# Hybrid decoder trunk with PEER retrieval on one core: retrieval tables in PSUM, earlier routing groups, sparse dots moved, VectorE taking half of the low parts

## The chip, the core and the metric

One core of a Trainium2 chip runs one program. The metric is the device time of one execution in microseconds. Engines: TensorE (PE, with its weight loads PEld), VectorE (DVE), ScalarE (ACT), GpSimd (POOL), and SyncE (SP), which here only issues DMAs.

## The reference

One layer of a decoder over 272 prompt tokens (16 of them learned meta tokens) and 32 sample tokens: a gated recurrence and a state-space model side by side, a layer norm, then the part that the change touches, PEER:

```
q = x @ w_q                                  # per head: two halves of 128
s = q . keys                                 # 128 keys per half
s1,i1 = top_k(s[half 0],16);  s2,i2 = top_k(s[half 1],16)
cand = s1[:,None] + s2[None,:];  sc,ci = top_k(cand,16)
e = i1[ci // 16]*128 + i2[ci % 16]           # 16 experts per head, of 16384
g = softmax(sc)
a = gelu(sum_d u_tab[e] * x)
y = sum over heads and k of g * a * v_tab[e]
x = layer_norm(2**0.25 * x + y)
```

All arithmetic is fp32 to within the accuracy of split products (below).

## The kernel before, in words

The first quarter (to about 230 us) is the recurrence, the state-space model and the first layer norm; the change leaves it alone. Then comes one stream of 272 blocks of 128x1024 words (512 KB each), loaded by SyncE into a ring of four buffers `raw`: 16 blocks of `w_q` (Q blocks), 128 of the table u (U blocks) and 128 of the table v (V blocks). Instead of fetching chosen rows for the prompt tokens, the kernel multiplies the whole tables and keeps what the routing chose.

Each block is split into a high part (ScalarE, line 1056, 128x512, two per block) and a low part (raw minus high, two per block), because TensorE multiplies in a shorter format and three products make up for it. In the Q and U blocks and the first two V blocks GpSimd makes the low parts (line 1949); in the V blocks VectorE does (line 1820). The tile `parts` holds four half blocks, so the high part of block b+2 can start when TensorE has used that half of block b. The semaphores hi_ready and lo_ready count the parts in the order of the stream.

A U block is 24 matmuls (line 890) of 240 columns: the products of 128 rows of u with 240 of the 256 prompt tokens (UD). For a plain U block ScalarE writes gelu of them to the tile `store` (line 1210). Meanwhile VectorE runs the retrieval: nine calls of `retrieve` (top-16 of the scores, the sums of candidates, top-16 of these, and the look-up of their keys), each over 128 rows: for four pairs of heads (g) two token tiles (t) each, and one call for the samples after the fourth. Its tiles tk_val, tk_idxf, tk_ab, tk_abf, tk_cand, tk_eq lie in SBUF. When all nine are done VectorE subtracts the largest (line 1712), ScalarE takes the exponential (line 1220, in its stream behind the third gelu of round EXP_ROUND, that is behind U block 50) and VectorE normalises. SyncE, at the same place of its own stream, issues eight small transfers to x_more and then, when the keys are known, eight to idx_more; VectorE turns these into rows to fetch (lines 1728, 1729).

From U block G_FIRST = 56 on, each of 64 blocks comes with a group of four prompt tokens. VectorE makes one-hot matrices of their keys (`hots`, lines 1743 and 1744, with the iota operand in PSUM), TensorE multiplies them to routing weights in PSUM (line 962), ScalarE copies those for the later blocks into `store` (line 1240), VectorE multiplies them into the earlier blocks (`apply`, line 1762) and gates the block before (`gate_block`, line 1751). The last eight U blocks, 120 to 127, have no group, only `gate_block`.

The last 16 prompt tokens (NM) and the 32 samples (NG) are handled by fetching rows: 48 fetches (FETCHES) of 128 rows by indirect DMA from GpSimd (`fetch_u`, line 1957), each followed by a dot product on VectorE (`dot`, line 1769, 128x1024) that counts up the semaphore dotted. Two buffers u_got alternate, so a fetch waits for the dot two before it. 24 dots lie in the groups, three in every eight; 24 in the V blocks, three in every five from V block 2. When the 48 are done, GpSimd fetches the v rows (line 1987).

A V block is 12 matmuls of 512 columns (line 996) with the weights w_hi (ScalarE) and w_lo (VectorE, line 1796). Layer norm and output follow.

Every engine runs its own stream in order; what is waited for is written out by hand as semaphore counts. A wait stops everything behind it on that engine. The dots with their fetches, as they stand before:

```
for b in range(G_FIRST, NK + 2):
    low_part(U_ROUND + b // 4, 2 * (b % 4))
    low_part(U_ROUND + b // 4, 2 * (b % 4) + 1)
    if b - G_FIRST - 1 in U_DOTS:
        fetch_u(U_DOTS[b - G_FIRST - 1] + 2)
```

Of the kernel before, what the change touches and what calls it, by code (L numbers as in the profile page):

```python
# [55 lines left out]
U_TURNS = (0, 3, 5)  # L56
V_TURNS = (0, 2, 4)
# [25 lines left out]
def trunk(nc, x_prompt, x_sample, meta, state, cols_in, s5bc, rows_in, masks_in, consts_in,  # L83
# [3 lines left out]
    with ctx:  # L87
        ARENA = 16512

        def at(name, first, shape, dt=F32):  # L90

            return nc.alloc_sbuf_tensor_at(name, shape, dt, offset=ARENA + 4 * first)

        def sem(name):
            return ctx.enter_context(nc.semaphore(name))
# [104 lines left out]
        u_got = [at(f"u_got{k}", 36864 + 1024 * k, [P, D]) for k in range(2)]  # L200
# [99 lines left out]
        def evacuated(eng, *name):  # L300
            eng.wait_ge(ps_read[J[name] % 8], J[name] // 8 + 1)
# [82 lines left out]
        u_row = [sem(f"u_row{k}") for k in range(2)]  # L384
        keys_known = sem("keys_known")
        more_moved = sem("more_moved")
        rows_more = sem("rows_more")
# [908 lines left out]
        def _(dve):  # L1296
# [357 lines left out]
                            last = V.match_replace(s, v[:, k], s, LOWEST)  # L1654
                    link(last)

            def retrieve(src, weights, keys):
# [3 lines left out]
                V.tensor_copy(tk_idxf[:, :, :], tk_idx[:, :, :])  # L1661
                link(V.tensor_tensor(tk_cand[:, :, :, :],
                                     v[:, :, 0, :].unsqueeze(3).broadcast_to([P, 2, TOPK, TOPK]),
                                     v[:, :, 1, :].unsqueeze(2).broadcast_to([P, 2, TOPK, TOPK]), ALU.add))
# [3 lines left out]
                V.tensor_scalar(tk_ab[:, 0, :, :], tk_ci[:, :, :], 4, None, ALU.logical_shift_right)  # L1668
                link(V.tensor_scalar(tk_ab[:, 1, :, :], tk_ci[:, :, :], 15, None, ALU.bitwise_and))
                link(V.tensor_copy(tk_abf[:, :, :, :], tk_ab[:, :, :, :]))  # L1670
                keys_of = tk_idxf[:, :, :].rearrange("p (h c) k -> p h c k", c=2)
                for c in range(2):
                    e = tk_eq[:, c, :, :, :].rearrange("p h k a -> p (h k) a")
                    last = V.tensor_tensor(
                        e, tk_abf[:, c, :, :].rearrange("p h k -> p (h k)").unsqueeze(2).broadcast_to([P, 32, TOPK]),
                        iota[:, 0:TOPK].unsqueeze(1).broadcast_to([P, 32, TOPK]), ALU.is_equal)
                link(last)
                for c in range(2):
                    e = tk_eq[:, c, :, :, :]
                    last = V.tensor_tensor(e, e, keys_of[:, :, c, :].unsqueeze(2).broadcast_to([P, 2, TOPK, TOPK]),  # L1680
                                           ALU.mult)
                link(last)
                for c in range(2):
                    link(V.reduce_sum(keys[:, c, :], tk_eq[:, c, :, :, :].rearrange("p h k a -> p (h k) a"), AX))

            def prompt_group(g):
                for t in range(2):
                    evacuated(dve, "sc", g, t)
                    retrieve(scores[:, t, 4 * g:4 * g + 4, :], tk_sc[:, PH * t + 2 * g:PH * t + 2 * g + 2, :],
                             idx_f[:, t, 0:2, 32 * g:32 * g + 32])  # L1690
# [5 lines left out]
            retrieve(scores_s, tk_sc[:, 2 * PH:2 * PH + 2, :], key_s)  # L1696


            for c in range(2):
# [65 lines left out]
            def dot(j):  # L1765

                x, a = (x_m, a_m[:, j:j + 1]) if j < NM else (x_s, a_s[:, j - NM:j - NM + 1])
                dve.wait_ge(u_row[j % 2], 16 * (j // 2 + 1))
                V.tensor_tensor_reduce(u_got[j % 2][:, :], u_got[j % 2][:, :], x[:, :], 1.0, 0.0,  # L1769
                                       ALU.mult, ALU.add, accum_out=a).then_inc(dotted, 1)  # L1770

            dve.wait_ge(res_moved, 16 * 8)
# [1 line left out]
            for g in range(GROUPS):  # L1774
# [14 lines left out]
                if g in U_DOTS:  # L1789
                    dot(U_DOTS[g])  # L1790
# [76 lines left out]
        def _(pool):  # L1867
# [79 lines left out]
            def low_part(i, q):  # L1947
                pool.wait_ge(hi_ready, 8 * i + (q + 1))
                G.tensor_tensor(parts[:, q % 4, 1, :], raw[:, (q // 2 + 2) % 4, (q % 2) * 512:(q % 2 + 1) * 512],  # L1949
                                parts[:, q % 4, 0, :].bitcast(F32), ALU.subtract).then_inc(lo_ready, 1)  # L1950

            def fetch_u(j):

                row = row_m[:, j:j + 1] if j < NM else row_u[:, 0, j - NM:j - NM + 1]
                if j >= 2:
                    pool.wait_ge(dotted, j - 1)
                G.indirect_dma_start(u_got[j % 2][:, :], None, u_rows,  # L1957
                                     bass.IndirectOffsetOnAxis(ap=row, axis=0)
                                     ).then_inc(u_row[j % 2], 16)
# [108 lines left out]
```

## Time and profile before

| | us |
|---|---|
| median of three runs | 1071.32 |
| lowest and highest run | 1070.95, 1074.23 |
| profiled execution, its own time | 1073.95 |
| profiled execution, span from first to last instruction | 1072.2 |
| TensorE busy in the span | 1034.3 (96%) |
| VectorE busy | 875.4 (82%) |
| GpSimd busy | 568.8 (53%) |
| ScalarE busy | 518.7 (48%) |

The rows below come from that one execution; times in them are us from the start of its span unless marked ns. U block 0 begins on TensorE at about 288 us, the groups at 452, the last eight U blocks at 685, the V blocks at 706. A row in brackets such as [5.79 <-DVE tk_sc L1712] gives how long the engine had been idle before the instruction and what released it.

### The profile page before, as it was taken

What the parts mean: (1) busy time and instruction counts of PE and PEld (TensorE: products, weight loads), DVE (VectorE), ACT (ScalarE), POOL (GpSimd) and SP (SyncE); (2) the same over time, 40 slices, a digit from 0 to 9 for tenths busy, and PEclk for the clock granted to TensorE, in tenths of its full rate; (3) what the DMA queues carried; (4) which work ended last, traced back from release to release, by engine and by line L of the source; (5) the groups of instructions that cost most, each with busy time, mean ns of one, the idle gap of its engine ahead of it and who ended that gap; (6) DMA issues with size and microseconds to landing.
All of it is one profiled execution on the core that took longest, in us unless ns stands there. A gap on an engine that the chain in (4) does not pass through costs nothing.

```text
span 1072.2 us, 21226 instructions
## 1 busy us (share of the span) xinstructions
PE 1034.3 (96%) x6898; PEld 899.0 (84%) x6898; DVE 875.4 (82%) x2031; ACT 518.7 (48%) x1098; POOL 568.8 (53%) x559
## 2 busy tenths in 40 slices
PE   6999989999999999899999999999899999999996
PEld 5785685479999999899999999987778888888885
DVE  6916878628999999899999999467787788888776
ACT  3241135125555555455555454555455555555563
POOL 4992431136699999787877886952122122211000
PEclk9999999999999999899999999999999999999999
DMA  7440725253455555566666665678988888888652
GB/s 270 104 156 1 231 83 158 79 182 133 145 169 190 190 191 194 186 214 208 196 202 200 203 199 181 207 239 285 333 296 280 298 291 293 291 286 288 215 191 86
DMA packets 76739, 218.30 MB, mean 204 GB/s; under 512 B 11840, under 2 KB 21184, under 8 KB 76560
## 3 DMA queue, kind: packets, MB, share of 16 engines
q1 hardware_dynamic: 64736, 175.61, 47.4%
q0 software_dynamic: 11520, 41.95, 13.9%
q8 instruction: 22, 0.36, 0.1%
q14 instruction: 29, 0.24, 0.1%
q10 hardware_dynamic: 432, 0.14, 0.1%
HBM read 211.15 MB, written 4.73 MB: 201 GB/s over the span
## 4 chain that ended last, share of the span: by engine, by line
PE 57%; POOL 15%; issue 15%; DVE 7%; DMA 4%; ACT 1%; SPq 0%; POOLq 0%; DVEq 0%; ACTq 0%
PE bank L996 26%; PE bank L890 22%; POOL parts L1949 8%; PE bank L962 5%; DMA u_got<-in_u_rows,row_u 2%; DMA raw<-in_blocks 1%; PE bank L1023 1%; PE bank L737 1%; DVE u_got L1769 1%; DVE parts L1820 1%; DMA x_tok<-in_x_prompt 1%; PE bank L756 1%; PE bank L669 1%; POOL c_pow L1887 1%; POOL pool_tmp L418 1%
## 5 line engine op out<-in xcount | busy, mean ns | idle before, releaser
L1056 ACT ACTIVATE parts<-raw 128x512 fp32r<-128x512 f32 x532 | 335.4, 632 | 361.8 <-PE bank L890 215.3
L1949 POOL TENSOR_TENSOR parts<-raw,parts 128x512 fp32r<-128x512 f32 x292 | 383.1, 1340 | 91.3 <-ACT parts L1056 89.6
L890 PE MATMUL bank<-xw,parts 128*128 128x240 f32 (+1 forms) x3456 | 417.8, 280 | 6.3 <-POOL parts L1949 5.1
L890 PEld LDWEIGHTS bank<-xw,parts 128*128 128x128 f32 x3456 | 404.3, 191 | 8.8 <-issue 7.4
L996 PE MATMUL bank<-parts,w_hi 128*128 128x512 f32 x992 | 307.2, 391 | 5.0 <-DVE w_lo L1796 5.0
L996 PEld LDWEIGHTS bank<-parts,w_hi 128*128 128x128 f32 x992 | 186.4, 188 | 46.4 <-DVE parts L1820 7.9
L1820 DVE TENSOR_TENSOR parts<-raw,parts 128x512 fp32r<-128x512 f32 x248 | 166.3, 689 | 63.7 <-ACT parts L1056 61.6
L996 PE MATMUL bank<-parts,w_lo 128*128 128x512 f32 x496 | 193.5, 390 | 0.0
L1987 POOL DMA_INDIRECT v_got<-in_blocks,row_u x32 | 36.0, 1125 | 140.2 <-DVE acc_s L1813 116.3
L996 PEld LDWEIGHTS bank<-parts,w_lo 128*128 128x128 f32 x496 | 93.4, 188 | 19.5
L1744 DVE TENSOR_SCALAR hot_g<-bank,idx_t 128x128 f32<-128x128 f32 x256 | 101.2, 395 | 0.0
L1957 POOL DMA_INDIRECT u_got<-in_u_rows,row_u x32 | 34.6, 1080 | 101.5 <-DVE a_s L1769 98.8
L1743 DVE TENSOR_SCALAR hot<-bank,idx_t 128x128 f32<-128x128 f32 x256 | 85.9, 336 | 0.1
L962 PE MATMUL bank<-hot_g,hot 128*128 128x128 f32 x512 | 67.9, 275 | 1.4 <-DVE hot_g L1744 1.4
L962 PEld LDWEIGHTS bank<-hot_g,hot 128*128 128x128 f32 x512 | 62.2, 192 | 1.7 <-DVE hot_g L1744 1.6
L1796 DVE TENSOR_TENSOR w_lo<-store,w_hi 128x256 fp32r<-128x256 f32 x126 | 54.2, 431 | 0.0
L659 PE MATMUL bank<-x_t,w_ring 128*128 128x304 f32 x192 | 49.4, 419 | 0.9 <-DVE x_t L484 0.9
L1259 ACT ACTIVATE w_hi<-store 128x256 fp32r (+1 forms) x120 | 48.3, 402 | 0.0
L659 PEld LDWEIGHTS bank<-x_t,w_ring 128*128 128x128 f32 x192 | 36.4, 190 | 13.6 <-issue 1.1
L1769 DVE CUSTOM_DVE_ANT_0 u_got<-u_got,x_samples 128x1024 f32<-128x1024 f32 x32 | 40.5, 1265 | 6.8 <-DMA u_got<-in_u_rows,row_u 6.8
L1751 DVE TENSOR_TENSOR store<-store,bank 128x240 f32<-128x240 f32 (+30 forms) x72 | 20.9, 290 | 24.3 <-ACT bank L1234 24.1
L1813 DVE SCALAR_TENSOR_TENSOR acc_s<-v_got,c_s,acc_s 128x1024 f32<-128x1024 f32 x31 | 39.6, 1278 | 0.0
(341 smaller groups left out, 1081.4 us busy)
## 6 DMA issues: line engine op xcount, KB each, us to landing
raw<-in_blocks SPq DMA_DIRECT2D x272, 512.0 KB, 3.4
w_ring<-in_w_in SPq DMA_DIRECT2D x5, 2048.0 KB, 8.9
w_ring<-in_w_out SPq DMA_DIRECT2D x2, 2048.0 KB, 8.1
s_samp<-in_state SPq DMA_DIRECT2D x8, 256.0 KB, 5.5
rows_ln<-in_rows SPq DMA_DIRECT2D x4, 512.0 KB, 7.0
out_hg_sample<-s_samp SPq DMA_DIRECT2D x8, 256.0 KB, 4.1
wglu<-in_w_glu SPq DMA_DIRECT2D x1, 1024.0 KB, 5.6
rows_emb<-in_rows SPq DMA_DIRECT2D x2, 512.0 KB, 4.7
```

Of the source, the lines that this page charges most:

```text
L659: last = mm(b[:, 0:NT], w[:, c, m * P:(m + 1) * P], x_t[:, c, :], start=c == 0, stop=c == DC - 1)
L890: last = mm(b[:, 0:cols], w[:, a, :], xw[:, x, c, 0:cols], start=(c == 0 and (a, x) == (0, 0)), stop=(c == DC - 1 and a == 1))
L962: last = mm(bank[6 + turn][:, u * P:(u + 1) * P], hot1[:, turn, u, :], hot_g[:, turn, u, :], start=True, stop=True)
L996: last = mm(bank[4 + 2 * t + half][:, :], w[:, s, t * P:(t + 1) * P], parts[:, 2 * s + half, a, :], start=first and k == 0, stop=False, sk ...
L1056: A(parts[:, q % 4, 0, :], raw[:, (s + 2) % 4, (q % 2) * 512:(q % 2 + 1) * 512], ACT.Copy).then_inc(hi_ready, 1)
L1259: A(w_hi[:, s % 2, :], store[:, bass.ds(4 * i + s, 1), :].squeeze(1), ACT.Copy).then_inc(whi_ready, 1)
L1743: V.tensor_scalar(hot1[:, g % 2, u, :], iota_ps, idx_t[:, 0, n:n + 1], None, ALU.is_equal)
L1744: last = V.tensor_scalar(hot_g[:, g % 2, u, :], iota_ps, idx_t[:, 1, n:n + 1], idx_t[:, 2, n:n + 1], ALU.is_equal, ALU.mult)
L1769: V.tensor_tensor_reduce(u_got[j % 2][:, :], u_got[j % 2][:, :], x[:, :], 1.0, 0.0, ALU.mult, ALU.add, accum_out=a).then_inc(dotted, 1)
L1796: V.tensor_tensor(v_weights(b, 1), store[:, b, :], v_weights(b, 0).bitcast(F32), ALU.subtract).then_inc(wlo_ready, 1)
L1820: V.tensor_tensor(v_parts(n, half, 1), raw[:, (n + 2) % 4, half * 512:half * 512 + 512], v_parts(n, half, 0).bitcast(F32), ALU.subtract).t ...
L1949: G.tensor_tensor(parts[:, q % 4, 1, :], raw[:, (q // 2 + 2) % 4, (q % 2) * 512:(q % 2 + 1) * 512], parts[:, q % 4, 0, :].bitcast(F32), AL ...
```

## The change

- EXP_ROUND is U_ROUND + 10 in place of 12: the exponential, and SyncE's sixteen small transfers, stand behind U block 42 in place of 50. G_FIRST is 48 in place of 56: groups come with blocks 48 to 111, and 16 U blocks (112 to 127) follow without a group.
- In the last six calls of `retrieve` the tables of values, float indices and both forms of the candidate numbers lie in PSUM bank 5; the values are copied there by one more instruction, so that the sums of candidates, the comparisons and the products have one operand in SBUF and one in PSUM.
- The 48 dots lie elsewhere: 20 in the groups, one in three; 14 in blocks 112 to 125, one in each; 14 in the V blocks, one in three from V block 2. From the 21st on they use three buffers u_got in place of two.
- In blocks 113 to 127 (`vector_low`) VectorE makes the second low part, behind the gate of the block two before and ahead of that block's dot. GpSimd's first low part there waits for its turn in the count lo_ready.
- GpSimd issues a fetch one block later than before behind its dot (b - 2 in place of b - 1).

```diff
-EXP_ROUND = U_ROUND + 12
-G_FIRST = 56
+EXP_ROUND = U_ROUND + 10
+G_FIRST = 48
...
-U_DOTS = {8 * (j // 3) + U_TURNS[j % 3]: j for j in range(24)}
-V_DOTS = {2 + 5 * ((j - 24) // 3) + V_TURNS[j % 3]: j for j in range(24, FETCHES)}
+GROUP_DOTS = 20
+TAIL_FIRST = G_FIRST + GROUPS
+U_DOTS = {G_FIRST + 3 * j: j for j in range(GROUP_DOTS)}
+TAIL_DOTS = {b: GROUP_DOTS + b - TAIL_FIRST for b in range(TAIL_FIRST, NK - 2)}
+V_FIRST = GROUP_DOTS + len(TAIL_DOTS)
+V_DOTS = {2 + 3 * (j - V_FIRST): j for j in range(V_FIRST, FETCHES)}
+def slot(j):
+    return j % 2 if j < GROUP_DOTS else j % 3
+SLOT_USES = {j: sum(slot(k) == slot(j) for k in range(j + 1)) for j in range(FETCHES)}
+SLOT_BEFORE = {j: max([k for k in range(j) if slot(k) == slot(j)], default=None) for j in range(FETCHES)}
+def vector_low(b):
+    return TAIL_FIRST < b < NK
...
+                val, idxf, ab, abf = psum_tk if in_psum else (tk_val, tk_idxf, tk_ab, tk_abf)
...
+                if in_psum:
+                    link(V.tensor_copy(val[:, :, :], tk_val[:, :, :]))
...
     # VectorE, blocks without a group
-            for b in range(G_FIRST + GROUPS - 1, NK - 2):
+            for b in range(TAIL_FIRST - 1, NK - 2):
                 gate_block(b, UD)
+                if vector_low(b + 2):
+                    i, q = U_ROUND + (b + 2) // 4, 2 * ((b + 2) % 4) + 1
+                    dve.wait_ge(hi_ready, 8 * i + q + 1)
+                    dve.wait_ge(lo_ready, 8 * i + q)
+                    V.tensor_tensor(parts[:, q % 4, 1, :], raw[:, (q // 2 + 2) % 4, 512:1024],
+                                    parts[:, q % 4, 0, :].bitcast(F32), ALU.subtract).then_inc(lo_ready, 1)
+                if b in TAIL_DOTS:
+                    dot(TAIL_DOTS[b])
...
     # GpSimd
-                if j >= 2:
-                    pool.wait_ge(dotted, j - 1)
+                if SLOT_BEFORE[j] is not None:
+                    pool.wait_ge(dotted, SLOT_BEFORE[j] + 1)
+                elif slot(j) == 2:
+                    pool.wait_ge(spread_full, 1)
...
             for b in range(G_FIRST, NK + 2):
-                low_part(U_ROUND + b // 4, 2 * (b % 4))
-                low_part(U_ROUND + b // 4, 2 * (b % 4) + 1)
-                if b - G_FIRST - 1 in U_DOTS:
-                    fetch_u(U_DOTS[b - G_FIRST - 1] + 2)
-            pool.wait_ge(rows_known, 1)
-            for j in range(len(U_DOTS) + 2, FETCHES):
+                low_part(U_ROUND + b // 4, 2 * (b % 4), turn=vector_low(b - 1))
+                if not vector_low(b):
+                    low_part(U_ROUND + b // 4, 2 * (b % 4) + 1)
+                if b - 2 in U_DOTS and U_DOTS[b - 2] + 2 < GROUP_DOTS:
+                    fetch_u(U_DOTS[b - 2] + 2)
+                if b == TAIL_FIRST - 1:
+                    pool.wait_ge(rows_known, 1)
+                    for j in range(GROUP_DOTS, GROUP_DOTS + 2):
+                        fetch_u(j)
+                if b - 2 in TAIL_DOTS:
+                    fetch_u(TAIL_DOTS[b - 2] + 3)
+                if b - 1 == TAIL_FIRST:
+                    fetch_u(GROUP_DOTS + 2)
+            for j in range(V_FIRST + 3, FETCHES):
                 fetch_u(j)
```

## Rows read from the trace of the kernel before

**Rows 1.** Costliest groups: busy us, mean ns of one, idle before.

```profile
L890 PE MATMUL bank<-xw,parts 128*128 128x240 f32 (+1 forms) x3456 | 417.8, 280 | 6.3 <-POOL parts L1949 5.1
```

**Rows 2.** Timeline (start us, us, instruction) of ScalarE and VectorE, U blocks.

```profile
299.83 0.35 ACT L1210 ACTIVATE store<-bank 128x240 f32<-128x240 f32 x1
...
430.47 0.63 ACT L1056 ACTIVATE parts<-raw 128x512 fp32r<-128x512 f32 x1 [0.66 <-PE bank L890]
431.01 0.35 ACT L1210 ACTIVATE store<-bank 128x240 f32<-128x240 f32 x1
...
687.99 0.40 DVE L1751 TENSOR_TENSOR store<-store,bank 128x240 f32<-128x240 f32 x1 [2.29 <-ACT bank L1234]
690.68 0.41 DVE L1751 TENSOR_TENSOR store<-store,bank 128x240 f32<-128x240 f32 x1 [2.29 <-ACT bank L1234]
```

**Rows 3.** Timeline at the exponential; windows (stretch, busy by engine, clock, DMA).

```profile
438.45 0.44 ACT L1220 ACTIVATE tk_sc<-tk_sc 128x288 f32<-128x288 f32 x1 [5.79 <-DVE tk_sc L1712]
...
440.90 5.45 PE L890 MATMUL bank<-xw,parts 128*128 128x240 f32 x24 [5.08 <-POOL parts L1949]
...
440.90:446.70 5.80, 5.80 (x27) 5.80 (x28) 3.32 (x5) 2.95 (x7) 4.88 (x4) 0.50 0.44 150
```

**Rows 4.** Windows, VectorE alone: the third retrieval; the last six, summed.

```profile
281.48:297.38 15.90, 15.32 (x59) 1.00 0.40 133
...
sum 134.76, DVE 131.30; mean DVE 65.65
```

**Rows 5.** Timeline of VectorE: candidate sums twice; a product with PSUM.

```profile
286.94 0.69 DVE L1662 TENSOR_TENSOR tk_cand<-tk_val 128x512 f32<-128x512 f32 x1
...
424.21 1.82 DVE L1662 TENSOR_TENSOR tk_cand<-tk_val 128x512 f32<-128x512 f32 x1
...
462.11 0.38 DVE L1762 TENSOR_TENSOR store<-store,bank 128x232 f32<-128x232 f32 x1
```

**Rows 6.** Timeline of SyncE, VectorE and TensorE ahead of the first group.

```profile
431.67 3.57 SPq L584 DMA_DIRECT2D x_more<-out_y_prompt  x8
...
437.69 5.12 SPq L587 DMA_DIRECT2D idx_more<-idx_f  x8
...
444.03 0.73 DVE L1728 SCALAR_TENSOR_TENSOR rowf_more<-idx_more 128x16 f32<-128x16 f32 x1 [1.74 <-DMA idx_more<-idx_f]
...
446.14 1.09 PE L951 MATMUL bank<-ident,idx_f 128*128 128x128 f32 x6
...
450.85 0.34 DVE L1743 TENSOR_SCALAR hot<-bank,idx_t 128x128 f32<-128x128 f32 x1
```

**Rows 7.** Durations by line (ns min/median/max); timeline from a dot to GpSimd.

```profile
L1769 DVE CUSTOM_DVE_ANT_0 u_got<-u_got,x_samples x32: 1209/1219/2209, 608.6 to 824.1; 128x1024 f32<-128x1024 f32 x32
...
L1957 POOL DMA_INDIRECT u_got<-in_u_rows,row_more x16: 937/959/1165, 448.5 to 581.6; - x16
...
L1820 DVE TENSOR_TENSOR parts<-raw,parts x210: 681/692/694, 708.1 to 1000.0; 128x512 fp32r<-128x512 f32 x105
...
457.04 0.08 DVE L1769 DVE_READ_ACCUMULATOR2_ANT a_more<- 128x1 f32 x1
...
457.39 0.96 POOL L1957 DMA_INDIRECT u_got<-in_u_rows,row_more  x1 [1.37 <-DVE a_more L1769]
...
458.35 7.52 POOL L1949 TENSOR_TENSOR parts<-raw,parts 128x512 fp32r<-128x512 f32 x6
```

**Rows 8.** Waits between 700 and 830 (total, times, longest); two windows.

```profile
ACT parts L1056 <- DMA raw<-in_blocks: 5.1, 1, 5.1
...
DVE u_got L1769 <- DMA u_got<-in_u_rows,row_u: 6.8, 5, 1.9
PE bank L996 <- DVE w_lo L1796: 5.0, 4, 2.8
...
650.00:675.00 25.00, 23.62 (x211) 23.43 (x210) 24.96 (x71) 12.40 (x32) 17.35 (x15) 1.00 0.53 170
...
764.14:767.55 3.41, 2.86 (x7) 2.28 (x8) 3.10 (x7) 0.94 (x3) 0.04 (x1) 0.50 0.93 336
```

More of the change, by code:

```diff
@@ L199, in trunk @@
         x_s = at("x_samples", 35840, [P, D])
-        u_got = [at(f"u_got{k}", 36864 + 1024 * k, [P, D]) for k in range(2)]
+        u_got = [at(f"u_got{k}", 36864 + 1024 * k, [P, D]) for k in range(3)]
         v_got = [at(f"v_got{k}", 36864 + 1024 * k, [P, D]) for k in range(3)] + [at("v_got3", 43264, [P, D])]
@@ L204, in trunk @@
         iota_ps = bank[4][:, 384:512]
+        psum_tk = (bank[5][:, 0:64].rearrange("p (m k) -> p m k", k=TOPK),
+                   bank[5][:, 64:128].rearrange("p (m k) -> p m k", k=TOPK),
+                   bank[5][:, 128:192].bitcast(U32).rearrange("p (c h k) -> p c h k", c=2, k=TOPK),
+                   bank[5][:, 192:256].rearrange("p (c h k) -> p c h k", c=2, k=TOPK))
         rows_ln2 = at("rows_ln2", 0, [P, 2, D])
@@ L383, in trunk @@
         rows_known = sem("rows_known")
-        u_row = [sem(f"u_row{k}") for k in range(2)]
+        u_row = [sem(f"u_row{k}") for k in range(3)]
         keys_known = sem("keys_known")
@@ L1655, in top16, with retrieve @@
                     link(last)
-            def retrieve(src, weights, keys):
+            def retrieve(src, weights, keys, in_psum):
                 top16(P, [(src[:, m, :], tk_val[:, m, :], tk_idx[:, m, :]) for m in range(4)])
+                val, idxf, ab, abf = psum_tk if in_psum else (tk_val, tk_idxf, tk_ab, tk_abf)
                 v = tk_val[:, :, :].rearrange("p (h c) k -> p h c k", c=2)
-                V.tensor_copy(tk_idxf[:, :, :], tk_idx[:, :, :])
+                v_other = val[:, :, :].rearrange("p (h c) k -> p h c k", c=2)
+                V.tensor_copy(idxf[:, :, :], tk_idx[:, :, :])
+                if in_psum:
+                    link(V.tensor_copy(val[:, :, :], tk_val[:, :, :]))
                 link(V.tensor_tensor(tk_cand[:, :, :, :],
                                      v[:, :, 0, :].unsqueeze(3).broadcast_to([P, 2, TOPK, TOPK]),
-                                     v[:, :, 1, :].unsqueeze(2).broadcast_to([P, 2, TOPK, TOPK]), ALU.add))
+                                     v_other[:, :, 1, :].unsqueeze(2).broadcast_to([P, 2, TOPK, TOPK]), ALU.add))
                 top16(P, [(tk_cand[:, h, :, :].rearrange("p a b -> p (a b)"), weights[:, h, :],
                            tk_ci[:, h, :]) for h in range(2)])
[L1668 to L1671, printed above, removed]
+                V.tensor_scalar(ab[:, 0, :, :], tk_ci[:, :, :], 4, None, ALU.logical_shift_right)
+                link(V.tensor_scalar(ab[:, 1, :, :], tk_ci[:, :, :], 15, None, ALU.bitwise_and))
+                link(V.tensor_copy(abf[:, :, :, :], ab[:, :, :, :]))
+                keys_of = idxf[:, :, :].rearrange("p (h c) k -> p h c k", c=2)
                 for c in range(2):
@@ L1674, in retrieve @@
                     last = V.tensor_tensor(
-                        e, tk_abf[:, c, :, :].rearrange("p h k -> p (h k)").unsqueeze(2).broadcast_to([P, 32, TOPK]),
+                        e, abf[:, c, :, :].rearrange("p h k -> p (h k)").unsqueeze(2).broadcast_to([P, 32, TOPK]),
                         iota[:, 0:TOPK].unsqueeze(1).broadcast_to([P, 32, TOPK]), ALU.is_equal)
@@ L1688, in prompt_group @@
                     evacuated(dve, "sc", g, t)
+                    if (g, t) == (1, 1):
+                        dve.wait_ge(ps_read[5], max(j for j in range(len(JOBS)) if j % 8 == 5) // 8 + 1)
                     retrieve(scores[:, t, 4 * g:4 * g + 4, :], tk_sc[:, PH * t + 2 * g:PH * t + 2 * g + 2, :],
-                             idx_f[:, t, 0:2, 32 * g:32 * g + 32])
+                             idx_f[:, t, 0:2, 32 * g:32 * g + 32], (g, t) >= (1, 1))
             prompt_group(0)
@@ L1695, in _ @@
                 evacuated(dve, "sc", g, 2)
-            retrieve(scores_s, tk_sc[:, 2 * PH:2 * PH + 2, :], key_s)
+            retrieve(scores_s, tk_sc[:, 2 * PH:2 * PH + 2, :], key_s, True)
             for c in range(2):
@@ L1767, in dot @@
                 x, a = (x_m, a_m[:, j:j + 1]) if j < NM else (x_s, a_s[:, j - NM:j - NM + 1])
-                dve.wait_ge(u_row[j % 2], 16 * (j // 2 + 1))
-                V.tensor_tensor_reduce(u_got[j % 2][:, :], u_got[j % 2][:, :], x[:, :], 1.0, 0.0,
+                dve.wait_ge(u_row[slot(j)], 16 * SLOT_USES[j])
+                V.tensor_tensor_reduce(u_got[slot(j)][:, :], u_got[slot(j)][:, :], x[:, :], 1.0, 0.0,
                                        ALU.mult, ALU.add, accum_out=a).then_inc(dotted, 1)
@@ L1788, in _ @@
                     apply(g)
-                if g in U_DOTS:
-                    dot(U_DOTS[g])
-            for b in range(G_FIRST + GROUPS - 1, NK - 2):
+                if G_FIRST + g in U_DOTS:
+                    dot(U_DOTS[G_FIRST + g])
+            for b in range(TAIL_FIRST - 1, NK - 2):
                 gate_block(b, UD)
+                if vector_low(b + 2):
[6 more added lines that the diff above has]
+                    dot(TAIL_DOTS[b])
             def w_low(b):
@@ L1945, in _, with low_part @@
             last.then_inc(s0_scaled, 1)
-            def low_part(i, q):
+            def low_part(i, q, turn=False):
                 pool.wait_ge(hi_ready, 8 * i + (q + 1))
+                if turn:
+                    pool.wait_ge(lo_ready, 8 * i + q)
                 G.tensor_tensor(parts[:, q % 4, 1, :], raw[:, (q // 2 + 2) % 4, (q % 2) * 512:(q % 2 + 1) * 512],
```

6 lines of the change are left out of this document (2 added, 4 removed).

## The prediction

> **What bounds the kernel now.** I began at the row of TensorE's first-matrix products in the table of costliest groups: 3456 matmuls, the largest piece of work, with only 6.3 us of idle time ahead of them [rows 1]. So in this half of the kernel TensorE is nearly never without work, and everything else is hidden behind it. The timeline of the last plain blocks shows the pace: VectorE's gate products follow each other at 687.99 and 690.68, so a block takes 2.69 us, with VectorE waiting 2.29 of them for TensorE's result [rows 2]. What can be won is therefore only where TensorE waits, where its clock is halved, or where its pace is above 2.69. I looked for those in turn. ScalarE's softmax exponential waits 5.79 us for VectorE's retrieval, TensorE then stands 5.08 us, and the 5.80 us behind it run at a granted clock of 0.50 [rows 3]. Between 700 and 830 us the waits view shows TensorE waiting 5.0 us in four places, the longest 2.8 [rows 8], and there too a stretch at 0.50. That is all there is to win, some 17 us; a change that makes TensorE wait anywhere else can lose more.
>
> **The change, part by part.**
>
> Exponential eight blocks earlier, retrieval through PSUM. ScalarE reaches the exponential 8 x 2.69 = 21.5 us earlier, and 1.3 us more if the plain blocks run at their floor. Its wait was 5.79, so retrieval must end 28.6 us earlier or the wait grows. Retrieval is VectorE's own time: the third of the nine, which happened to meet little of GpSimd, took 15.90 us; the six that the change moves into PSUM took 134.76 together [rows 4]. The difference is GpSimd: the same addition of 512 elements takes 0.69 us when it begins ahead of a low part, and 1.82 when GpSimd is already at one [rows 5]. With one operand in PSUM this does not show: the 232-element product of store with a PSUM bank took 0.38 us inside a stretch of six unbroken GpSimd low parts [rows 5, 7]. So I put each of the six at 15.9 plus 0.3 for the added copy and PSUM's own cost: 97 us instead of 134.8, 37.6 us saved against the 28.6 needed. The exponential's wait goes: 5.08 us of standing, and 5.80 us at half clock worth 2.9: **-8.0**. If only three quarters of the saving came, 28.2, the wait would be just about gone too.
>
> Plain blocks. From 299.83 to 431.01 there are 48 blocks: 131.18 us, 2.73 each, 1.9 us above the floor [rows 2]. What delays them are the operations that hold GpSimd up, which the PSUM operands mostly remove: **-1.5** (bounds 0 and -1.9).
>
> Groups start at block 48. The SyncE queue issues the eight x_more transfers (3.57 us) and then the eight idx_more ones; before, it waited between them for the keys, and VectorE took the result up at 444.03, 6.34 us after the first of the eight [rows 6]. Now the keys are there early, so counted from the first x_more issue, VectorE goes on at 3.6 + 6.3 = 9.9. From there to the end of the first routing matrices it was 6.9 us (450.85), of which up to 3.2, to the end of the transposes at 447.23, were partly waiting; so they are ready at 13.7 to 16.8 [rows 6]. TensorE wants them when five more blocks and the transposes are done: 5 x 2.69 + 1.1, less the 1.2 us by which the first x_more issue (431.67) lags TensorE's end of block 50 (430.47, where ScalarE's waiting high part is let go [rows 2]), 13.3. Late by 0.4 to 3.5; I take **+2.3**, since two small casts stand in that stretch. Raw transfers queued behind the sixteen issues are late by less than this and hidden in it. Group blocks themselves stay as they are: their dots fall from 3 in 8 to 1 in 3, and VectorE has not been what TensorE waits for, except 1.38 us in the stretch from 650 to 675 (23.62 busy of 25) [rows 8], which I leave at 0 (bounds 0 and -1.4).
>
> The last U blocks, 112 to 127. This is where I expect the change to lose. Three orders are now tied together. GpSimd makes the first low part of block b, then waits for the dot that VectorE runs at b-2, then issues the next fetch, then makes the first low part of b+1. VectorE, ahead of that dot, makes the second low part of the same block b, which waits for GpSimd's first. So the ring first low part, second low part, dot, fetch, next first low part is run once per block, and none of its pieces can overlap another. By the rows [rows 7]: low part on GpSimd 1.25 (six in 7.52), low part on VectorE 0.69, dot 1.22 and its accumulator read 0.08, hand-over to GpSimd 0.27 (457.12 to 457.39), fetch 0.96, after which the next low part starts at once (458.35). The sum is 4.47 us; the hand-over from GpSimd to VectorE is not in the trace and I bound it by 0 and 0.27, taken as swallowed by the 0.05 us overlaps of back-to-back instructions. TensorE needs 2.69 per block, so each turn costs 1.78. The first turn starts from TensorE: ScalarE's high part and gelu end 0.89 us after TensorE's end of the block (430.47 to 431.36) and the gate takes 0.41 [rows 2], then 0.69 + 1.30 + 0.27 + 0.96 + 1.25, in all 5.8, where TensorE wants block 115 after 2 x 2.69 = 5.38: 0.4 late. Thirteen more turns follow, to block 128, the first V block: 0.4 + 13 x 1.78 = **+23.5** (bounds 19 with dots and fetches at their shortest and the first turn hidden, 28 with the hand-over and a fetch of 1.17, the longest of its row). GpSimd's saved half, 1.25 us per block, buys nothing, because it was hidden: before, two low parts fitted in 2.69.
>
> A rule that bears on this stretch: the Trainium skill, SBUF — State Buffer, section "SBUF: two separate sides", says that a VectorE instruction with two SBUF inputs and a GpSimd instruction that reads SBUF take one shared port pair in turn, the loser blocking fully. This case's trace agrees, as the dot shows with 1.22 us at its usual and 2.21 at its longest [rows 7]. By that rule alone, without the ring, the block would cost the three pieces that use the pair, which is the second rival below; with the ring they already follow one another, so the sum stays.
>
> V blocks. 14 dots at one in three blocks with three buffers replace 24 at three in five with two. VectorE waited 6.8 us for fetched rows there, TensorE 5.0 us in all [rows 8]. The three short ones, 5.0 - 2.8 = 2.2, go. The 2.8 one follows ScalarE's 5.1 us wait for a raw block, in a burst that the change leaves (residual and layer-norm rows), with two fetches in place of three: 0.52 MB at the 336 GB/s of that stretch is 1.5 us off the wait, and the 3.41 us at clock 0.50, worth 1.7, should not come. **-5.4** (bounds -3 and -6.7).
>
> **Sum.** -8.0 - 1.5 + 2.3 + 23.5 - 5.4 = +10.9 us. The profiled execution took 1073.95 us (1072.2 span and 1.75 around it): 1084.9 on that scale. It lies 2.6 above the median of the three runs, 1071.32, so in medians I predict 1082.
>
> **Rivals.**
> 1. The ring does not bind, faster: if the fetch's wait finds the dot done, the tail stays at 2.69 and all other terms remain: 1071.3 - 12.6 = 1058.7. It decides at 12.6 / 14 = 0.9 us per block, that is where the ring is under 3.6 us. For it: GpSimd has only 2.2 us of work per block there (low part and fetch) and VectorE 2.4 (gate, low part, dot). Against it: the order of the waits, in which I find no free step.
> 2. Port pair alone, faster: 1.25 + 0.69 + 1.22 = 3.16 us per block, 0.47 over, 14 blocks, +6.6: 1065.3. For it: dots that meet a low part take up to 2.21 us. Against it: the ring is longer by dot-to-fetch and fetch. The Trainium skill's rule on the port pair, cited above, would give this time.
> 3. The clock falls in the tail, slower yet: TensorE would be busy 2.69 of 4.47 us. At half clock a block takes 5.38 and TensorE itself sets the pace: 14 x 2.69 - 23.5 = 14 us more, 1096. For it: half clock followed stands of 5.08 and 2.8 us. Against it: it did not follow the 1.38 us stand, where the clock stayed 1.00 [rows 8], and the stands here are 1.78.
> 4. PSUM operands do not help: the exponential waits 5.79 + 22.8 = 28.6 us, TensorE about 28 and its clock, in place of 8.0: some 1110. Against it the 0.38 us row [rows 5].
>
> **How the numbers follow.** My sum 0.66, its own range 1075 to 1090; rival 1 0.08, rival 2 0.09, rival 3 0.12, rival 4 0.05. Within 0.3%, 3.2 us, a measurement of this kernel can hardly tell a change from none: faster is below 1068.1, slower above 1074.5. Rivals 1 and 2 give faster, 0.15 after a little of rival 2 goes to same; same takes this and the low end of my sum, 0.07; the rest is slower, 0.78. The range 1065 to 1092 leaves out rival 1, most of rival 4 and half of rival 3, under 0.2.
>
> **What would show it.** Right: no wait at the exponential, six retrievals near 16 us, a short stand of TensorE ahead of the first routing, then from block 114 on first low parts on GpSimd about 4.5 us apart, each behind a fetch that waits for a dot, and TensorE idle about 1.8 us per block until V begins, some 24 us of it; V with waits of 1 to 2 us. Wrong: GpSimd's low parts 2.7 us apart in the tail (rival 1), 3.2 (rival 2), a granted clock of 0.50 through it (rival 3), or the exponential waiting longer than before (rival 4).

## The result, and the profile after

The changed kernel took 1084.25 us (median of three runs, 1082.80 to 1088.33) against 1071.32 before: a ratio of 1.0121, 95% interval 1.0070 to 1.0172. It is slower, by 12.9 us in medians where 10.9 was predicted (1082). The profiled execution of the changed kernel took 1082.80 us, with a span of 1080.3 against 1072.2. By stage, from the starts and ends in the two timelines:

| stage | before, us | after, us | difference | predicted |
|---|---|---|---|---|
| to the end of the gelu of U block 0 | 293.2 | 291.5 | -1.7 | 0 |
| to the end of the gelu of the first block with a group (8 blocks fewer, 21.5 at 2.69) | 164.0 | 133.5 | -8.9 besides these | -8.0 -1.5 +2.3 = -7.2 |
| the 64 groups | 228.1 | 229.0 | +0.9 | 0 |
| from the last group's gelu to the first V product (8 blocks more) | 20.5 | 65.6 | +23.6 besides these | +23.5 |
| V blocks | 346.5 | 340.7 | -5.8 | -5.4 |
| the end | 20.0 | 20.0 | 0 | 0 |
| sum | 1072.2 | 1080.3 | +8.1 | +10.9 |

The first stage holds nothing of the change and differs by 1.7 between these two executions; without it the sum is +9.8. The medians differ by 12.9 us and these two executions by 8.85 (1073.95 is near the highest of the runs before, 1082.80 the lowest after), so the table accounts for the smaller difference only, and that the median came within 2.3 us of the forecast is in part luck.

The row of the first-matrix products in the page of the changed kernel, which answers to [rows 1], and the waits view of 640 to 735 us (engine, tile, line <- releaser: us in total, times, longest):

```profile
L908 PE MATMUL bank<-xw,parts 128*128 128x240 f32 (+1 forms) x3456 | 416.6, 279 | 19.7 <-POOL parts L1983 18.8
```

```profile
POOL u_got L1993 <- DVE a_s L1793: 40.9, 16, 6.5
DVE parts L1821 <- POOL parts L1983: 29.4, 13, 2.3
PE bank L908 <- POOL parts L1983: 18.8, 13, 1.5
```

TensorE works as long as before, but it now waits 18.8 us for low parts, all in the last 16 U blocks, thirteen times: once for 0.41 us, twelve times for 1.53. A last wait of 1.5 stands ahead of the first V product. The other two rows close the circle: VectorE waits for GpSimd's low part (13 times) and GpSimd's fetch waits for VectorE's dot (16 times in this stretch). The timeline of two turns (start us, us, instruction [idle before <- releaser]):

```profile
664.63 1.28 POOL L1983 TENSOR_TENSOR parts<-raw,parts 128x512 fp32r<-128x512 f32 x1
668.12 0.96 POOL L1993 DMA_INDIRECT u_got<-in_u_rows,row_u  x1 [2.21 <-DVE a_s L1793]
669.10 1.27 POOL L1983 TENSOR_TENSOR parts<-raw,parts 128x512 fp32r<-128x512 f32 x1
...
666.01 0.69 DVE L1821 TENSOR_TENSOR parts<-raw,parts 128x512 fp32r<-128x512 f32 x1 [2.31 <-POOL parts L1983]
666.62 1.22 DVE L1793 CUSTOM_DVE_ANT_0 u_got<-u_got,x_samples 128x1024 f32<-128x1024 f32 x1
667.76 0.08 DVE L1793 DVE_READ_ACCUMULATOR2_ANT a_s<- 128x1 f32 x1
...
670.47 0.69 DVE L1821 TENSOR_TENSOR parts<-raw,parts 128x512 fp32r<-128x512 f32 x1 [2.31 <-POOL parts L1983]
...
666.05 2.94 PE L908 MATMUL bank<-xw,parts 128*128 128x240 f32 x24 [1.53 <-POOL parts L1983]
670.51 2.93 PE L908 MATMUL bank<-xw,parts 128*128 128x240 f32 x24 [1.52 <-POOL parts L1983]
```

Read it from 664.63 on, with no step beside another: GpSimd's low part 1.28, 0.10 to VectorE, VectorE's low part 0.61 to the dot's start, the dot and its read 1.22, 0.28 to GpSimd, fetch 0.98 to the next low part: 4.47 us, the next at 669.10. TensorE has 24 matmuls for each such turn and stands 1.53. Its granted clock stays 1.00 meanwhile, as a row of the windows view shows (stretch; busy time of TensorE, its weight loads, VectorE, ScalarE, GpSimd; clock; DMA share; GB/s):

```profile
675.00:700.00 25.00, 17.34 (x144) 16.52 (x144) 12.85 (x24) 8.23 (x16) 11.79 (x11) 1.00 0.75 235
```

The start of the groups, in the timeline:

```profile
407.99 0.45 DVE L1740 TENSOR_REDUCE tk_sum<-tk_sc 128x18 f32<-128x288 f32 x1 [11.14 <-ACT tk_sc L1238]
...
415.33 1.02 DVE L1752 SCALAR_TENSOR_TENSOR rowf_more<-idx_more 128x16 f32<-128x16 f32 x1 [3.92 <-DMA idx_more<-idx_f]
...
423.82 4.04 DVE L1793 CUSTOM_DVE_ANT_0 u_got<-u_got,x_more 128x1024 f32<-128x1024 f32 x1 [1.12 <-DMA u_got<-in_u_rows,row_more]
...
420.18 1.16 PE L980 MATMUL bank<-hot_g,hot 128*128 128x128 f32 x8 [0.78 <-DVE hot_g L1768]
...
430.23 1.16 PE L980 MATMUL bank<-hot_g,hot 128*128 128x128 f32 x8 [2.60 <-DVE hot_g L1768]
...
419.29 7.48 POOL L1983 TENSOR_TENSOR parts<-raw,parts 128x512 fp32r<-128x512 f32 x6
```

ScalarE's exponential, which waited 5.79 us before [rows 3], waits for nothing: VectorE is done early and waits 11.14 us for it. Its retrievals no longer lengthen beside GpSimd: the sums of candidates, which took 0.69 and 1.82 us in [rows 5], take the same in all six calls (durations by line, ns min/median/max), and those of the first two begin 15.48 us apart, at 301.41 and 316.89:

```profile
L1684 DVE TENSOR_TENSOR tk_cand<-tk_val,bank x6: 686/686/689, 301.4 to 384.8; 128x512 f32<-128x512 f32 x6
```

TensorE stands 0.78 us ahead of the first routing, and 2.60 ahead of the third: the first dot waited 1.12 us for its rows and then took 4.04 beside six low parts that GpSimd ran without a break, and the one-hot matrices stand behind that dot. The rows of the routing products show what the groups lost and won by this, before and after; the 1.38 us stand that the kernel before had late in its groups (at 654.87) is gone:

```profile
L962 PE MATMUL bank<-hot_g,hot 128*128 128x128 f32 x512 | 67.9, 275 | 1.4 <-DVE hot_g L1744 1.4
L980 PE MATMUL bank<-hot_g,hot 128*128 128x128 f32 x512 | 67.8, 275 | 3.4 <-DVE hot_g L1768 3.4
```

In the V blocks the four stands of [rows 8] have become one of 1.6 (the row of low parts is the ring's last turn):

```profile
PE bank L1014 <- DVE w_lo L1828: 1.6, 1, 1.6
PE bank L1014 <- POOL parts L1983: 1.5, 1, 1.5
```

### The profile page after: what moved, and what is told of

It reads as the page before. It is cut to its first block, busy times and chain, and to the rows that moved or that the text cites. A ratio compares the mean times of both kernels' runs of the same rounds, so it can differ in the third digit from the quotient of the medians.

```text
span 1080.3 us, 21206 instructions
## 1 busy us (share of the span) xinstructions
PE 1031.3 (95%) x6898; PEld 896.9 (83%) x6898; DVE 841.7 (78%) x2060; ACT 520.1 (48%) x1098; POOL 541.7 (50%) x544
## 4 chain that ended last, share of the span: by engine, by line
PE 55%; POOL 22%; issue 13%; DVE 4%; DMA 2%; SPq 1%; ACT 1%; POOLq 0%; ACTq 0%; DVEq 0%
PE bank L1014 30%; PE bank L908 16%; POOL parts L1983 14%; PE bank L980 5%; POOL u_got L1993 1%; PE bank L1041 1%; PE bank L755 1%; DMA raw<-in_blocks 1%; PE bank L774 1%; PE bank L687 1%; DMA u_got<-in_u_rows,row_more 1%; POOL c_pow L1919 1%; POOL pool_tmp L436 1%; POOL pool_tmp L438 1%; DMA iota<-in_consts 1%
## 5 line engine op out<-in xcount | busy, mean ns | idle before, releaser
L908 PE MATMUL bank<-xw,parts 128*128 128x240 f32 (+1 forms) x3456 | 416.6, 279 | 19.7 <-POOL parts L1983 18.8
L1983 POOL TENSOR_TENSOR parts<-raw,parts 128x512 fp32r<-128x512 f32 x277 | 357.7, 1298 | 124.0 <-ACT parts L1074 118.2
L1775 DVE TENSOR_TENSOR store<-store,bank 128x240 f32<-128x240 f32 (+30 forms) x80 | 24.3, 304 | 19.2 <-ACT bank L1252 19.0
```

The source lines that it names most:

```text
L908: last = mm(b[:, 0:cols], w[:, a, :], xw[:, x, c, 0:cols], start=(c == 0 and (a, x) == (0, 0)), stop=(c == DC - 1 and a == 1))
```

## The experiments

"Tail" is the time from the end of the last routing product to the first V product, over 45.6 us, which is what it takes in the two runs where nothing delays it (e7, e9). The kernel before was run beside each group of kernels: medians 1070.19 (e1 to e4), 1072.2 (e5 to e7), 1073.35 (e8, e9, e6 again). The ratio is taken over all runs and need not be the quotient of two medians (e1: 0.9964, and 0.9940 by medians).

| run | median us | ratio to before, 95% | tail over 45.6, us |
|---|---|---|---|
| the change | 1084.25 | 1.0121 [1.0070, 1.0172] | 23.6 |
| e1, fetch one block later | 1063.74 | 0.9964 [0.9939, 0.9989] | 4.8 |
| e2, GpSimd makes all low parts | 1083.63 | 1.0132 [1.0109, 1.0155] | 24.2 |
| e3, PSUM tables alone | 1063.33 | 0.9937 [0.9917, 0.9958] | none (order of before) |
| e4, no PSUM tables | 1103.26 (one run) | | 23.5 |
| e5, e1 + SyncE earlier | 1069.69 | 0.9980 [0.9958, 1.0001] | 4.6 |
| e6, half the tail dots | 1060.48 | 0.9900 [0.9876, 0.9924] | 3.1 |
| e6 again | 1059.86 | 0.9883 [0.9864, 0.9902] | 1.6 |
| e7, no tail dots | 1064.11 | 0.9930 [0.9907, 0.9953] | 0 |
| e8, e6 with SyncE as in the change | 1060.00 | 0.9882 [0.9855, 0.9910] | 2.1 |
| e9, a quarter of the tail dots | 1060.21 | 0.9877 [0.9849, 0.9904] | 0 |

**e1: cut the ring at the fetch.** The fetch that waits for the dot of block b - 2 is issued one low part later; the amount of work is the same.

```diff
-                if b - 2 in TAIL_DOTS:
-                    fetch_u(TAIL_DOTS[b - 2] + 3)
+                if b - 3 in TAIL_DOTS:
+                    fetch_u(TAIL_DOTS[b - 3] + 3)
```

> The changed kernel with one edit: in the last U blocks GpSimd issues each fetch one block later (behind the first low part of b for the dot of block b-3, not b-2). Ring theory: a ring of first low part, second low part, dot, fetch now spans two blocks, 4.47 us for two, under TensorE's 2.69 for one, so TensorE no longer stands there: GpSimd's first low parts 2.7 us apart, the thirteen stands of 1.53 us gone, about 23 us less than the changed kernel, so 1059 to 1063 us. Rival, port pair: low part 1.25, low part 0.69 and dot 1.22 still exclude one another, 3.16 us a block, so 1066 to 1069 us and stands of about 0.5 us a block. Rival, clock: no difference in the granted clock is expected to matter by either.

The tail fell from 23.6 to 4.8 us and the kernel became faster than before. So the order of the waits was the loss, not the work in it. The median, 1063.74, lies between the two ranges that were expected, because something like the second rival of the prediction is left; the timeline of e1:

```profile
676.95 1.47 POOL L1993 DMA_INDIRECT u_got<-in_u_rows,row_u  x1 [0.16 <-issue]
678.44 1.44 POOL L1983 TENSOR_TENSOR parts<-raw,parts 128x512 fp32r<-128x512 f32 x1
680.03 1.48 POOL L1993 DMA_INDIRECT u_got<-in_u_rows,row_u  x1
...
676.90 0.69 DVE L1821 TENSOR_TENSOR parts<-raw,parts 128x512 fp32r<-128x512 f32 x1 [0.93 <-POOL parts L1983]
677.51 1.22 DVE L1793 CUSTOM_DVE_ANT_0 u_got<-u_got,x_samples 128x1024 f32<-128x1024 f32 x1
...
679.98 0.69 DVE L1821 TENSOR_TENSOR parts<-raw,parts 128x512 fp32r<-128x512 f32 x1 [0.93 <-POOL parts L1983]
...
683.10 2.93 PE L908 MATMUL bank<-xw,parts 128*128 128x240 f32 x24 [0.15 <-POOL parts L1983]
```

GpSimd never waits now: fetch 1.47 beside VectorE's low part and dot, low part 1.44, 3.08 us per block (676.95 to 680.03). In the ring the same two took 0.96 and 1.28, alone; with these and its 0.16 of issue GpSimd would need 2.40, less than TensorE's 2.69. What lengthens them is the turn-taking: the dot ends at 678.73, GpSimd's low part 1.15 later, VectorE's next low part begins 0.10 after that, at 679.98, and the next dot 0.61 later; with its 1.22 that makes 3.08. The rival's sum was 3.16 per block for the same three pieces.

**e2: the work of the change in the ring's other half.** VectorE makes no low part in the tail; the dots stay.

```diff
 def vector_low(b):
-    return TAIL_FIRST < b < NK
+    return False
```

> The changed kernel with GpSimd making both low parts in the last U blocks, as before; dots and fetches stay where the change puts them. Ring theory: without VectorE's low part in it the ring is open; what is left is GpSimd's own work, 2 x 1.25 + 0.96 = 3.46 us a block with dots slowed by low parts, 0.8 to 1.3 us over TensorE's 2.69, so 14 blocks cost 11 to 18 us in place of 23.6: 1072 to 1079 us. Rival, port pair alone made the tail slow: two low parts and a dot of 1.22 are 3.7 us a block against 3.2, so this would be slower than the changed kernel by some 7 us, about 1091 us.

This missed: the tail stayed as long (24.2), though no order ties the engines. The timeline of e2:

```profile
685.75 2.42 DVE L1793 CUSTOM_DVE_ANT_0 u_got<-u_got,x_samples 128x1024 f32<-128x1024 f32 x1
...
684.55 2.52 POOL L1983 TENSOR_TENSOR parts<-raw,parts 128x512 fp32r<-128x512 f32 x2
687.23 1.76 POOL L1993 DMA_INDIRECT u_got<-in_u_rows,row_u  x1 [0.16 <-issue]
689.00 2.52 POOL L1983 TENSOR_TENSOR parts<-raw,parts 128x512 fp32r<-128x512 f32 x2
691.68 1.76 POOL L1993 DMA_INDIRECT u_got<-in_u_rows,row_u  x1 [0.16 <-issue]
...
690.43 2.93 PE L908 MATMUL bank<-xw,parts 128*128 128x240 f32 x24 [1.52 <-POOL parts L1983]
```

GpSimd works without a pause: two low parts 2.52, fetch 1.76, 0.16 of issue, 4.45 us per block (687.23 to 691.68). I had counted the fetch at 0.96, its price alone. The dot, which is ready at 685.75 in the middle of the low parts, ends near 688.2 in place of 687.0, and the fetch lies beside its second half. At 0.96 the block would have cost 3.6, still over 2.69. So VectorE's low part is needed if a dot comes with every block; the change's fault is not that it is there.

The Trainium skill, SBUF — State Buffer, section "SBUF: two separate sides", warns that a transfer issued from GpSimd's queue stalls while VectorE holds the shared port pair, because its descriptors can't be written, and names VectorE's two-port performance modes as the case. The trace here fits that, with another instruction: a dot with two SBUF inputs, beside which the fetch took 1.76 us instead of 0.96.

**e3: the PSUM tables alone,** in the kernel before; nothing else of the change (`retrieve` with its tables; the diff above shows its main lines).

> The kernel before with the retrieval tables in PSUM for the last six calls and nothing else changed. Theory: six retrievals of 15.5 us end some 40 us earlier, the exponential and TensorE's stand of 5.1 us with its half clock go (8.0 us), the plain blocks run at 2.69 (1.7 us), and one to three us come back because SyncE's small transfers now follow one another while TensorE does not wait: 1063 to 1066 us. Rival: the tables do nothing without the earlier exponential: within 3 us of before.

As expected: 1063.33, 0.9937. The 5.08 us stand of [rows 3] is gone. This part of the change is worth 6.9 us by itself (1070.19 - 1063.33).

**e4: the change without them.**

```diff
             def retrieve(src, weights, keys, in_psum):
+                in_psum = False
```

> The changed kernel with the retrieval tables left in SBUF, all else as changed. Theory: retrievals take 23 us again, ScalarE reaches the exponential 22 us earlier than the kernel before and waits about 28 us there, TensorE stands about 27 us; against the changed kernel some 25 to 31 us more, 1109 to 1116 us. Rival: the earlier place of the exponential is harmless since VectorE finishes in time: within 5 us of the changed kernel.

ScalarE waits and TensorE stands, in the waits view of e4 from 380 to 440 us:

```profile
ACT tk_sc L1238 <- DVE tk_sc L1737: 20.9, 1, 20.9
```

```profile
PE bank L908 <- POOL parts L1984: 20.2, 1, 20.2
```

Direction and place as expected, the size too large by a third (27 expected, 20.2 measured), in the one run that there is. I had not counted that while TensorE stands, GpSimd has no low parts to make (4.46 us busy of the 24 from 411 to 435), so that VectorE's last retrieval runs undisturbed: its sums of candidates take 0.69 us at 418.82, those of the call before 1.82 at 399.95.

**e5: the small transfers one round earlier,** on top of e1, to see which of the two stands at the start of the groups comes from late keys.

```diff
-            with sp.Fori(0, EXP_ROUND + 1, 1) as i:
+            with sp.Fori(0, EXP_ROUND, 1) as i:
...
-            with sp.Fori(EXP_ROUND + 1, V_ROUND + 4, 1) as i:
+            with sp.Fori(EXP_ROUND, V_ROUND + 4, 1) as i:
```

> The kernel with the later fetch, and SyncE's sixteen small transfers one round (four blocks) earlier in its stream, so that the rows of the first fetches and the one-hot matrices are known about 10 us earlier. Theory: the two stands of TensorE at the first groups, 0.77 and 2.61 us, and the half clock behind them (3.4 us, worth 1.7) go, 3 to 5 us less than with the later fetch alone: 1059 to 1061 us. Rival: the second stand comes from the first dot, which was 4.04 us long against GpSimd's low parts wherever it starts; then only the 0.77 goes, 1062 to 1064 us.

A miss, 1069.69: no better than e1 (0.9980 against 0.9964, the intervals overlap). The profiled execution, 1066.08, was the shortest of ten, so what follows does not tell why the median lies 3.6 us higher. Timeline of e5:

```profile
407.45 1.15 ACT L1074 ACTIVATE parts<-raw 128x512 fp32r<-128x512 f32 x2 [3.50 <-DMA raw<-in_blocks]
...
423.91 6.22 DVE L1793 CUSTOM_DVE_ANT_0 u_got<-u_got,x_more 128x1024 f32<-128x1024 f32 x1 [0.53 <-DMA u_got<-in_u_rows,row_more]
...
421.56 7.49 POOL L1983 TENSOR_TENSOR parts<-raw,parts 128x512 fp32r<-128x512 f32 x6
...
432.50 1.16 PE L980 MATMUL bank<-hot_g,hot 128*128 128x128 f32 x8 [3.07 <-DVE hot_g L1768]
```

A raw block, queued behind the transfers, is now late by 3.50 us at ScalarE. The second stand is larger, 3.07, and its cause stands in the second row: the dot begins early in GpSimd's six low parts (421.56 to 429.05) and ends at 430.13, 1.08 after the last of them.

**e6: fewer dots in the tail, and the first dot later,** on top of e5.

```diff
-U_DOTS = {G_FIRST + 3 * j: j for j in range(GROUP_DOTS)}
-TAIL_DOTS = {b: GROUP_DOTS + b - TAIL_FIRST for b in range(TAIL_FIRST, NK - 2)}
+U_DOTS = {G_FIRST + 2 + 3 * j: j for j in range(GROUP_DOTS)}
+TAIL_DOTS = {b: GROUP_DOTS + (b - TAIL_FIRST) // 2 for b in range(TAIL_FIRST, NK - 2, 2)}
...
-V_DOTS = {2 + 3 * (j - V_FIRST): j for j in range(V_FIRST, FETCHES)}
+V_DOTS = {2 + 2 * (j - V_FIRST): j for j in range(V_FIRST, FETCHES)}
```

> As the kernel with the earlier transfers, and the first dot two groups later, dots in every second of the last U blocks (7 in place of 14), the other 7 in the V blocks, one in two in place of one in three. Theory: with a fetch in every second block GpSimd has 2 x 1.44 + 1.48 + 0.16 = 4.5 us of work for two blocks, under TensorE's 5.38, so the tail runs at 2.69 and the 4.7 us that were left there go; V stays without waits for rows: 1054 to 1058 us. Rival: what was left in the tail is not GpSimd's; then the tail keeps at least 2.9 us a block, and the time stays within 2 us of the kernel with the earlier transfers.

1060.48, faster than both kernels, though 2.5 us above the expected range (1054 to 1058). The second stand is gone, 0.38 is left of the first, and 1.10 comes from the late raw block; V took no longer than in the change (340.3). The tail keeps 3.1 us (1.6 when run again), which the theory had at nothing. It counted GpSimd's work, but GpSimd waits again, 0.94 us in every two blocks, and two blocks take 6.04 us (666.26 to 672.30) where TensorE needs 5.38:

```profile
666.26 1.30 POOL L1983 TENSOR_TENSOR parts<-raw,parts 128x512 fp32r<-128x512 f32 x1
668.51 2.15 POOL L1983 TENSOR_TENSOR parts<-raw,parts 128x512 fp32r<-128x512 f32 x1 [0.94 <-ACT parts L1074]
...
672.30 1.30 POOL L1983 TENSOR_TENSOR parts<-raw,parts 128x512 fp32r<-128x512 f32 x1
```

So an order of turns is left here too, a shorter one, by this trace; no run takes it apart.

**e7: no dots in the tail,** on top of the change.

```diff
-TAIL_DOTS = {b: GROUP_DOTS + b - TAIL_FIRST for b in range(TAIL_FIRST, NK - 2)}
+TAIL_DOTS = {}
...
-V_DOTS = {2 + 3 * (j - V_FIRST): j for j in range(V_FIRST, FETCHES)}
+V_DOTS = {2 + 3 * (j - V_FIRST) // 2: j for j in range(V_FIRST, FETCHES)}
```

> The changed kernel without dots in the last U blocks: VectorE's low parts stay there, the 14 dots go to the V blocks (28, two in three blocks, three buffers). Theory: without dot and fetch the ring is gone, GpSimd has 1.3 us a block, so the tail runs at 2.69, 23.5 us less there; the V blocks carry more fetched rows than in the kernel before (0.67 a block against 0.6), so of the 5.4 us won there some 3 to 6 come back: 1063 to 1068 us. Rival: VectorE's low part itself, with its wait for GpSimd's first and its place behind the gate, slows the tail: first low parts over 3 us apart, 1070 us and more.

As expected, 1064.11. The tail runs at 2.69 per block with VectorE's low parts in it: these alone cost nothing, and without the dot there is no ring. The 28 dots in V are paid for there, as the waits view of e7 from 700 to 780 us has it (in the longest of its six runs, 1067.53):

```profile
ACT parts L1074 <- DMA raw<-in_blocks: 7.8, 2, 7.3
...
PE bank L1014 <- DVE w_lo L1828: 5.2, 1, 5.2
```

**e8 and e9: around e6.** e8 is e6 with SyncE's bounds as in the change. e9 is e8 with a dot in every fourth tail block.

```diff
-TAIL_DOTS = {b: GROUP_DOTS + (b - TAIL_FIRST) // 2 for b in range(TAIL_FIRST, NK - 2, 2)}
+TAIL_DOTS = {b: GROUP_DOTS + (b - TAIL_FIRST) // 4 for b in range(TAIL_FIRST, NK - 2, 4)}
...
-V_DOTS = {2 + 2 * (j - V_FIRST): j for j in range(V_FIRST, FETCHES)}
+V_DOTS = {2 + 9 * (j - V_FIRST) // 5: j for j in range(V_FIRST, FETCHES)}
```

> The run e6 with SyncE's small transfers put back behind block 42. Theory (moving them one round earlier bought nothing, since the second stand came from the first dot; it only made a raw block late): the stand of 1.1 us at 408 goes, the stand ahead of the first routing is 0.8 as in the changed kernel, the second one stays gone because the first dot is still two groups later; span 1057.3 to 1058, time 1059 to 1061, the same as e6 or up to 0.5 us faster. Rival (the two-group delay was enough only because the keys came earlier): a stand of 2 us or more comes back near 428, with 3.4 us of half clock, and the time is 1062 to 1064.

> As e8, with a dot in every fourth tail block (4 of them) and 24 in the V blocks, five in nine. Theory (each tail dot costs about 0.4 us through its fetch, e6 kept 3.0 us over the floor for 7): the tail is 1.3 us over the floor in place of 3.0, V must not lose more than that: 1058 to 1060. Rival (V is where dots cost): V gets stands of 2 to 5 us as with 28 dots there, with 3.4 to 6.8 us of half clock, and the time is 1061 to 1064.

> The same kernel as e6, on the chip of e8 and e9, so that the three are compared side by side: 1060 to 1061 if this chip is like the last, a ratio to the kernel before of 0.988 to 0.992.

All three lie at 0.988; e9, with 1060.21, lies between its two expected ranges. In e8 the stand for the raw block is gone, the one ahead of the first routing is back at 0.77, and the second stays gone: its first dot begins at 431.80, past the six unbroken low parts (421.81 to 429.28).

```profile
431.80 1.44 DVE L1793 CUSTOM_DVE_ANT_0 u_got<-u_got,x_more 128x1024 f32<-128x1024 f32 x1
...
429.97 1.05 PE L980 MATMUL bank<-hot_g,hot 128*128 128x128 f32 x8
```

So the place of the first dot decided the second stand, and the SyncE shift only moved a wait of about 1 us. In e9 the tail is at its floor (1.3 over was expected), but V gives it back, in the timeline and in the waits view of 690 to 760 us of the profiled execution (1062.09):

```profile
750.62 1.15 ACT L1074 ACTIVATE parts<-raw 128x512 fp32r<-128x512 f32 x2 [5.49 <-DMA raw<-in_blocks]
```

```profile
PE bank L1014 <- DVE w_lo L1828: 3.4, 1, 3.4
```

## Why the prediction was right

Each step of its sum, in its order:

- **Exponential and retrieval, -8.0: right.** The stand and its half clock are gone. Retrieval kept ahead by 11.1 us, where the step had 37.6 - 28.6 = 9.0 to spare, with 15.5 us per call where it had 16.2. e3 and e4 show the PSUM operands to be the reason: alone they bring 6.9 us, and without them the same schedule stands for 20.2.
- **Plain blocks, -1.5: slightly more,** towards its bound of 1.9 (2.1 by its own figures, 131.18 - 48 x 2.69): the gelus of U blocks 1 and 42 start at 295.55 and 405.85, 2.69 per block.
- **Start of the groups, +2.3: mis-sized, and partly another cause.** Late keys cost 0.78 (the step's range began at 0.4). 2.60 came at a place that the step did not look at, the first dot beside GpSimd's low parts. The step priced the transfers of the keys and let the group blocks "stay as they are"; but the first dot now met six unbroken low parts, where before it had met the end of four (from 450.97, for 5.05 us) and took 2.79. e5 (dot 6.22, stand 3.07) and e8 (dot 1.44, no stand) show this. The sum, 3.38, still lies in the step's range of 0.4 to 3.5, by chance.
- **Group blocks, 0 (bounds 0 and -1.4): at the bound.** The 1.38 us stand is gone, and with it went part of what the first dot cost: the row of the groups in the table above has only +0.9 with the stand of 2.60 in it.
- **Tail ring, +23.5: right,** with 23.6 measured and a period of 4.47 predicted and measured. The first turn came 0.41 late, 0.4 predicted. That the period agrees to the last digit is luck in the pieces: the unknown hand-over to VectorE was 0.10 (bounds 0 and 0.27, taken as 0) and three others were 0.01 to 0.03 longer, while the accumulator read, counted as 0.08 behind the dot, lay within its 1.22, and VectorE's low part held the dot for 0.61, not 0.69. The bounds of 19 and 28 do not follow from what is named for them: these pieces give about 22.7 and 30. TensorE stands 1.53 per turn and not the 1.8 that was to be seen, 20.3 us in all: a block behind a stand takes 2.94 us, one that follows another at once 2.69. e1 shows the ring to be the cause: opening it at one place, with all its work kept, took 18.8 us off.
- **V blocks, -5.4: right,** -5.8, one stand of 1.6 and no half clock left. It repeats: from the first V product to the last, e3 with the dots of before takes 357.1 us (357.4 before), e1 and e2 with those of the change 350.7 and 349.7 (351.6 in the change). Whether the third buffer or the smaller number of dots did it was not varied.

Of the rivals, the first (no ring) and the fourth (PSUM no help) fell by the trace. The third fell too: through thirteen stands of 1.5 us the granted clock stayed 1.00. The second was wrong for this kernel, since the ring is longer, but it is close to what e1 runs into: 3.08 per block where it had 3.16.

Five expectations missed by more than 0.5 us. e2 and e4 did for the price of one operation beside another: e2 took the fetch at its price alone, e4 took VectorE's contended price while its opponent stood still. In e1 the turns that remained cost more than nothing and less than its rival had for them; e6 left them out. In e5 the second stand grew where it was to go or to stay, and the rest of its miss is open.

What stays open: how the dots are best divided between the tail and V. e6, e8 and e9 divide them differently and lie within each other's intervals. Why a raw block is late in V by 3 to 7 us may be the burst named in the prediction; it was not varied, so that is not shown.

## What to carry to other kernels

Walk each engine's stream once around a block and write down who waits for whom: three waits, each harmless in itself, that close into a circle make the block as long as their sum, and one issue placed one block later opens it (23.6 to 4.8 us here). After an order is opened, price the pieces beside what they then meet, not alone. When work is moved earlier, look at what the other engines are catching up on at its new place.

## What the runs showed of the hardware

- A dot with two SBUF inputs that becomes ready while GpSimd runs low parts back to back does not get in between them: it took 4.04 (the change) and 6.22 us (e5) beside six, and 2.42 (e2) beside two, where alone it takes 1.22. In all three it ended about 1.1 us after the last of these low parts.
- The other way round, a fetch issued from GpSimd beside VectorE's SBUF work takes 1.47 (e1) to 1.76 us (e2) to issue, alone 0.96.
- TensorE stands of nearly the same length had different sequels: 2.60 us in the change and 2.61 in e7 (at the start of the groups) were followed at the full 2.4 GHz, 2.61 in e1 by 3.41 us at 1.2 GHz and 2.58 in e2 by 6.83, as these rows of the windows views show, of the change and then of e1:

```profile
430.20:436.00 5.80, 5.77 (x51) 5.77 (x52) 5.80 (x23) 2.38 (x6) 3.87 (x4) 1.00 0.52 187
```

```profile
431.01:434.42 3.41, 3.41 (x19) 3.41 (x18) 3.41 (x13) 1.06 (x2) 0.37 (x2) 0.50 0.52 179
```

So the stand costs half such a stretch more in one execution (1.7 us in e1) and nothing in the next, and comparisons of kernels at this size need their intervals.
